# A hybrid decoder trunk: the first chunk's gated linear unit ahead of its attention, the next chunk's first projections beside it, and ScalarE swapping halves for the rotations

**Profiler page.** One profiled execution on the slowest core, in us unless ns is written; L12 is line 12 of the kernel. 1 busy time (PEld: TensorE's weight loads), 2 busy tenths in 40 slices (PEclk: granted clock), 3 DMA queues, 4 the chain that ended last, 5 costly groups with the idle time before them and its releaser, 6 DMA issues.

```text
span 1389.5 us, 27228 instructions; the slowest of 8 cores (1378.1 to 1389.5 us)
## 1 busy us (share of the span) xinstructions
PE 1122.5 (81%) x8496; PEld 503.8 (36%) x8496; DVE 941.6 (68%) x1242; ACT 896.7 (65%) x1447; POOL 604.8 (44%) x604
## 2 busy tenths in 40 slices
PE   2676878887887766889988998899889998887875
PEld 1322333333444334334344343343433433422222
DVE  3781364445455235489999998999989989888422
ACT  2343355445454332598898988988889889899422
POOL 2000062043151322365565555655655555555476
PEclk9998999999999988799999999999999999988899
DMA  9932350161150661520020100200202000000056
GB/s 206 187 62 51 79 170 17 47 188 39 39 162 9 176 124 46 122 32 1 2 32 2 27 7 1 32 2 1 32 1 32 2 1 1 2 1 2 30 197 196
DMA packets 58234, 82.02 MB, mean 59 GB/s; under 512 B 15568, under 2 KB 44496, under 8 KB 58096
## 3 DMA queue, kind: packets, MB, share of 16 engines
q1 hardware_dynamic: 40640, 61.06, 15.0%
q0 software_dynamic: 17456, 19.24, 9.6%
HBM read 70.04 MB, written 20.45 MB: 65 GB/s over the span
## 4 chain that ended last, share of the span: by engine, by line
PE 35%; DVE 18%; ACT 16%; issue 15%; POOL 7%; SPq 4%; DMA 3%; ACTq 1%; DVEq 1%; POOLq 0%
PE ps L667 7%; DVE arena L1382 6%; PE ps L836 5%; PE ps L829 5%; ACT ps L1152 4%; SPq L462 4%; ACT arena L1137 3%; DVE arena L1238 3%; ACT arena L1146 3%; PE ps L923 3%; PE ps L935 2%; PE ps L912 2%; POOL arena L642 2%; PE ps L889 2%; PE ps L786 2%
## 5 line engine op out<-in xcount | busy, mean ns | idle before, releaser
L621 POOL TENSOR_TENSOR arena<-arena 128x512 f32<-128x512 f32 (+1 forms) x296 | 373.2, 1261 | 320.9 <-DVE arena L1372 244.3
L1382 DVE TENSOR_TENSOR arena<-arena,ps 128x1024 bf16<-128x1024 f32 (+1 forms) x296 | 355.6, 1201 | 15.7 <-ACT ps L1152 13.8
L1137 ACT ACTIVATE arena<-ps 128x1024 f32<-128x1024 f32 x288 | 292.4, 1015 | 0.9 <-PE ps L895 0.9
L1372 DVE SCALAR_TENSOR_TENSOR arena<-arena 128x512 f32<-128x512 f32 (+1 forms) x296 | 229.6, 776 | 43.1 <-ACT arena L1137 38.1
L1152 ACT ACTIVATE ps<-ps 128x512 f32<-128x512 f32 (+1 forms) x296 | 170.8, 577 | 81.0 <-PE ps L912 43.8
L836 PE MATMUL ps<-arena 128*128 128x512 bf16 (+1 forms) x832 | 203.3, 371 | 10.3 <-DMA arena<-w 8.5
L667 PE MATMUL ps<-arena 128*128 128x512 bf16 (+3 forms) x840 | 179.1, 364 | 34.2 <-ACT arena L1059 16.6
L1146 ACT ACTIVATE arena<-arena 128x512 bf16<-128x512 f32 x288 | 178.9, 621 | 0.2
L935 PE MATMUL ps<-arena 128*64 128x256 bf16 x1152 | 132.8, 291 | 27.0 <-DVE arena L1382 18.7
L912 PE MATMUL ps<-arena 128*128 128x512 bf16 x288 | 112.5, 391 | 22.8 <-ACT arena L1146 22.4
L1184 DVE SCALAR_TENSOR_TENSOR arena<-ps,arena 128x512 f32<-128x512 f32 x66 | 46.5, 747 | 121.8 <-POOL arena L549 121.8
(11 more groups left out here) (125 smaller groups left out, 1395.4 us busy)
## 6 DMA issues: line engine op xcount, KB each, us to landing
arena<-x SPq DMA_DIRECT2D x32, 512.0 KB, 6.2
arena<-w POOLq DMA_DIRECT2D x13, 1024.0 KB, 14.3
hd<-arena SPq DMA_DIRECT2D x17, 512.0 KB, 3.0
arena<-hd SPq DMA_DIRECT2D x16, 512.0 KB, 4.3
out<-arena SPq DMA_DIRECT2D x16, 512.0 KB, 4.4
arena<-arena SPq DMA_DIRECT2D x32, 135.0 KB, 3.1
arena<-wout POOLq DMA_DIRECT2D x2, 2048.0 KB, 26.6
x1d<-arena SPq DMA_DIRECT2D x12, 256.0 KB, 2.9
```

Source lines behind the costliest of these rows:

```text
L621: e.tensor_tensor(out=sx[g % 2][0:p, :, 0:w], in0=e_sb[g % 4][0:p, :, 0, 0:w], in1=e_sb[g % 4][0:p, :, 1, 0:w], op=ALU.add).then_inc(s_s, 1)
L1137: e.activation(out=e_sb[g % 4], in_=zs.rearrange('p (s r q) -> p s r q', s=2, r=2), func=AF.Exp).then_inc(s_e, 1)
L1372: e.scalar_tensor_tensor(out=eb[0:p, :, 1, 0:w], in0=eb[0:p, :, 0, 0:w], scalar=1.0, in1=eb[0:p, :, 1, 0:w], op0=ALU.add, op1=ALU.mult).th ...
L1382: e.tensor_tensor(out=out, in0=e_sb[g % 4][0:p, :, :, 0:w], in1=X.unsqueeze(2).to_broadcast([p, 2, 2, w]), op=ALU.mult).then_inc(s_a, 1)
```

**Timings so far.**

| what | value |
|---|---|
| median of three runs | 1390.09 us |
| the profiled execution: its time, its span | 1391.11 us, 1389.5 us |
| granted TensorE clock, mean of the slowest core | 0.940 |
| PE, DVE, ACT, POOL busy over the span | 1122.5, 941.6, 896.7, 604.8 us |
| 62 to 90 us: PE, DVE, ACT busy | 19.25, 24.76, 8.99 us |
| 90 to 101 us: PE, DVE, ACT busy | 9.45, 6.10, 8.19 us |
| 101 to 108 us: PE, DVE, ACT busy | 6.59, 3.56, 2.85 us |
| 108 to 121 us: PE, DVE, ACT busy | 0.00, 1.04, 1.46 us |

**Computes.**

```python
def apply_rope(x, pos):          # heads of 64, halves of 32
    x1, x2 = xf[..., :half], xf[..., half:]
    return jnp.concatenate([x1 * cos - x2 * sin, x2 * cos + x1 * sin], axis=-1)

def swa_conv_mixer(h, pos, w_in, sinks, conv_w, conv_b, ln_g, ln_b, w_pw2, w_out):
    q, k, v, g_a, glu_in, g_b = _split(h @ w_in, AB_SPLITS)
    q, k = apply_rope(q, pos), apply_rope(k, pos)          # heads split off first
    a = sliding_window_sink_attention(q, k, v, sinks).reshape(b, l, SWA_WIDTH) * jax.nn.silu(g_a)
    u = glu_in[..., :CONV_CHANNELS] * jax.nn.sigmoid(glu_in[..., CONV_CHANNELS:])
    c = jax.nn.silu(layer_norm(causal_depthwise_conv(u, conv_w, conv_b), ln_g, ln_b))
    c = (c @ w_pw2) * jax.nn.silu(g_b)
    return jnp.concatenate([a, c], axis=-1) @ w_out
```

**Modification.** The slots of iteration -1 are laid out anew (34 in place of 32): chunk 0's b and a projections in slots 10 to 17, ga in 18 to 21, the transposes of chunk 1 in slots 11, 13, 15 and 17, attention in slots 22 to 33 with chunk 1's k, V and q projections in slots 22, 23, 25, 27, 29 and 31. The parts of `w0` are loaded in the new order. For chunks 0 and 1 ScalarE copies the four groups of 32 partitions of a projection from PSUM into `ropeB` with the halves changed over, and VectorE does one product of 128 partitions on them and a subtraction.

```diff
--- before.py
+++ after.py
@@ -23,7 +23,7 @@
 
 C_K, C_V, C_Q, C_GLU, C_GA, C_GB = 0, 1, 2, 6, 14, 18
 
-W0_PARTS = [(0, 2), (2, 6), (14, 18), (6, 10), (10, 14), (18, 22)]
+W0_PARTS = [(0, 2), (2, 6), (6, 10), (10, 14), (14, 18), (18, 22)]
 K_ID, K_TRI, K_COMP, K_ONES, K_ONE, K_ID32 = 0, 128, 256, 384, 512, 576
 K_SBM = 608
 LT = T - PAD
@@ -88,7 +88,7 @@
     return PAD if c == 0 else 0
 
 
-ATT0 = 14
+ATT0 = 22
 
 
 def slot_conv(c):
@@ -173,7 +173,7 @@
 def nslots(it):
 
     if it < 0:
-        return 32
+        return 34
     return slot_out(it) + 2 * CH[it][1] if it < NCH else 11
 
 
@@ -184,12 +184,12 @@
     kvq = [('k', 0), ('V', 0)] + [('q', i) for i in range(4)]
     units = [(x, i) for i in range(4) for x in 'ba']
     if it < 0:
-        for t, item in enumerate([('T', b) for b in range(4)] + kvq + [('ga', i) for i in range(4)] + kvq):
+        for t, item in enumerate([('T', b) for b in range(4)] + kvq + units + [('ga', i) for i in range(4)]):
             slots[t].append(item)
         for k in range(4):
-            slots[10 + k].append(('T', 4 + k))
-        for t, item in enumerate(units):
-            slots[ATT0 + 8 + t].append(item)
+            slots[11 + 2 * k].append(('T', 4 + k))
+        for t, item in zip([0, 1, 3, 5, 7, 9], kvq):
+            slots[ATT0 + t].append(item)
     elif it < NCH - 1:
         if it == 0:
             for i in range(4):
@@ -339,7 +339,7 @@
 
         xfirst = [xin[0], xin[1], hres[1], hres[2]] + [xsecond[:, i, :] for i in range(4)]
         ptmp = [A.f32(512) for _ in range(2)]
-        ths = [ptmp[0]] + [og] * (NCH - 1)
+        th = og
         xs1 = [A.bf16(D) for _ in range(2)]
         x1s = [A.bf16(D) for _ in range(2)]
         junk = A.bf16(D)
@@ -392,6 +392,7 @@
 
         s_pk, s_pv, s_pq, s_pb, s_pa, s_pga, s_pgb = (sem('s_pk'), sem('s_pv'), sem('s_pq'), sem('s_pb'), sem('s_pa'),
                                                       sem('s_pga'), sem('s_pgb'))
+        s_turn = sem('s_turn')
         s_rope, s_radd, s_v, s_th, s_u, s_halo, s_ga, s_gb = (sem('s_rope'), sem('s_radd'), sem('s_v'), sem('s_th'), sem('s_u'),
                                                               sem('s_halo'), sem('s_ga'), sem('s_gb'))
 
@@ -1042,8 +1043,20 @@
                 e.activation(out=cact[:, i, 0:n], in_=zn[i % 2][:, 0:n], func=AF.Silu, scale=vecs[:, V_LNG + i:V_LNG + i + 1],
                              bias=vecs[:, V_LNB + i:V_LNB + i + 1]).then_inc(s_cact, 1)
 
+            def turn(c, r, bk):
+
+                n = dims(c)[3] - dims(c)[2]
+                ac.wait_ge(s_pk if r == 0 else s_pq, c + 1 if r == 0 else 4 * c + r)
+                ac.wait_ge(s_radd, 5 * c + r)
+                for q in range(4):
+                    src = 32 * (q ^ 1)
+                    m_ = e.activation(out=ropeB[32 * q:32 * q + 32, 0:n], in_=bank(bk)[src:src + 32, 0:n], func=AF.Copy)
+                m_.then_inc(s_turn, 1)
+
             def main_work(it, s, kind, i):
                 c = main_chunk(it, s, kind)
+                if kind in 'kq' and c < 2:
+                    turn(c, 0 if kind == 'k' else i + 1, MAIN_BANK[it, s, kind, i])
                 if kind not in ('V', 'b', 'ga', 'gb'):
                     return
                 b0, nb, lo, nt = dims(c)
@@ -1056,7 +1069,7 @@
                     ac.wait_ge(s_pb, 4 * c + i + 1)
                     ac.wait_ge(s_u, 4 * c + i)
                     ac.wait_ge(s_mixa, b0)
-                    e.activation(out=ths[c][:, 0:nt - lo], in_=bank(bk)[:, 0:nt - lo], func=AF.Tanh, scale=0.5).then_inc(s_th, 1)
+                    e.activation(out=th[:, 0:nt - lo], in_=bank(bk)[:, 0:nt - lo], func=AF.Tanh, scale=0.5).then_inc(s_th, 1)
                 elif kind == 'ga':
                     ac.wait_ge(s_pga, 4 * c + i + 1)
                     ac.wait_ge(s_og, b0)
@@ -1193,7 +1206,7 @@
                 dv.wait_ge(s_av, n + 1)
                 dv.wait_ge(s_esink, 1)
                 dv.wait_ge(s_mixa, n)
-                dv.wait_ge(s_u, 4 * (c + 1) if c else 0)
+                dv.wait_ge(s_u, 4 * (c + 1))
                 dv.wait_ge(s_ga, 4 * c + 4)
                 e.tensor_tensor(out=den[:, 0:4 * w].rearrange('p (i q) -> p i q', i=4),
                                 in0=bank(7)[:, 0:4 * w].rearrange('p (i q) -> p i q', i=4),
@@ -1232,18 +1245,23 @@
                 dv.wait_ge(d_cs, 16 * (c + 1))
                 dv.wait_ge(s_radd, 5 * c + r)
                 dv.wait_ge(s_cact, 4 * (c - 1) if c >= 2 else 0)
+                if c < 2:
+
+                    dv.wait_ge(s_turn, 5 * c + r + 1)
+                    dv.wait_ge(s_zk, 1)
+                    e.tensor_tensor(out=ropeA[:, 0:n], in0=bank(bk)[:, 0:n], in1=cs[:, 0, lo:lo + n], op=ALU.mult)
+                    e.tensor_tensor(out=ropeB[:, 0:n], in0=ropeB[:, 0:n], in1=cs[:, 1, lo:lo + n], op=ALU.mult).then_inc(s_rope, 1)
+                    dv.wait_ge(s_rope, 5 * c + r + 1)
+
+                    dst = kT[:, 512 * c + lo:512 * c + lo + n] if r == 0 else qTs[c][:, r - 1, lo:lo + n]
+                    e.tensor_tensor(out=dst, in0=ropeA[:, 0:n], in1=ropeB[:, 0:n], op=ALU.subtract).then_inc(s_radd, 1)
+                    return
                 e.tensor_tensor(out=ropeA[:, 0:n], in0=bank(bk)[:, 0:n], in1=cs[:, 0, lo:lo + n], op=ALU.mult)
                 for q in range(4):
                     src = 32 * (q ^ 1)
                     m_ = e.tensor_tensor(out=ropeB[32 * q:32 * q + 32, 0:n], in0=bank(bk)[src:src + 32, 0:n],
                                          in1=cs[src:src + 32, 1, lo:lo + n], op=ALU.mult)
                 m_.then_inc(s_rope, 1)
-                if c < 2:
-
-                    dv.wait_ge(s_rope, 5 * c + r + 1)
-                    dv.wait_ge(s_zk, 1)
-                    dst = kT[:, 512 * c + lo:512 * c + lo + n] if r == 0 else qTs[c][:, r - 1, lo:lo + n]
-                    e.tensor_tensor(out=dst, in0=ropeA[:, 0:n], in1=ropeB[:, 0:n], op=ALU.add).then_inc(s_radd, 1)
 
             def gained(dst, bk, gcol):
                 return e.tensor_tensor(out=dst, in0=bankbf(bk).rearrange('p (k n) -> p k n', k=8),
@@ -1288,7 +1306,7 @@
                     dv.wait_ge(s_pa, 4 * c + i + 1)
                     dv.wait_ge(s_th, 4 * c + i + 1)
                     dv.wait_ge(s_halo, c + 1)
-                    e.scalar_tensor_tensor(out=ubuf[:, i, 30:30 + n], in0=ths[c][:, 0:n], scalar=1.0, in1=bank(bk)[:, 0:n],
+                    e.scalar_tensor_tensor(out=ubuf[:, i, 30:30 + n], in0=th[:, 0:n], scalar=1.0, in1=bank(bk)[:, 0:n],
                                            op0=ALU.add, op1=ALU.mult).then_inc(s_u, 1)
                 elif kind == 'P':
                     evict(0, i, bk)
```

**Outcome.** The kernel now needs 0.79% less time.

| | before | after |
|---|---|---|
| time of the profiled execution | 1391.11 us | 1378.38 us |
| span of its slowest core | 1389.5 us | 1376.7 us |
| ratio of the times, 95% interval | | 0.9921 (0.9901 to 0.994) |
| granted TensorE clock, slowest core | 0.940 | 0.936 |
| the convolution of chunk 0 starts, median of the eight cores | 120.7 us | 109.5 us |

The changed kernel is faster by 0.8%. The ratio leaves out two runs in which the cores of one die had a lower granted clock, 0.87 to 0.90 against 0.94 (1411 and 1414 us).

The account below looks back on a forecast made before the run. The shifted copies hold the convolution before the change, the attention's last exponential after it; the start moves from 121.0 to near 105 us, and 1390.1 - 16 + 1 gives 1375. Predicted 1375.5 us, range 1370 to 1383.

Parts of the forecast that it names:

- TensorE's idle stretch before the convolution was the wait for the shifted copies: First layer's start: TensorE idle from 107.6 to 121.0 us; SyncE's 16 copies, some 0.65 us each, alone hold the convolution.
- When the parts before the attention end: Chunk 0: rotations end near 53 us, the last unit product near 69, the gate projections near 75.
- When the copies are in place, about 83 us: Chunk 0's shifted copies, 13 us from product to convolution, are in place by about 83 us under the attention, costing nothing.
- no engine is full where the change acts: At the start of the first layer, where the change acts, no engine is full.
- sharing the rotation between two engines makes the attention stretch better: Rotation of 512 columns: VectorE 2.1 us, ScalarE 2.0, before about 4.3 on VectorE; single one 4.4, stretch better shared.
- the forecast's sum for the stretch: Attention: ScalarE's exponentials, reciprocals and copies about 25 us, with waits 28 to 31, so attention ends between 103 and 107.
- the one buffer makes the two engines take turns: Rotations: `ropeB` is single, so ScalarE and VectorE take turns and a single rotation gets no shorter, 4.4 us.
- the forecast's 16 us for both together: Chunk 0's convolution starts near 105 us in place of 121.0; 16 us is taken off the time.
- the rest of the program shifts by the same time, less a microsecond or so: After the convolution's start: the program is unchanged and shifts, less one microsecond or so: 1390.1 - 16 + 1 gives 1375.
- narrow copies might cost 1.3 us each and eat the gain: Strongest way to no gain: ScalarE's forty copies at 1.3 us add some 30 us, time 1400; slower overall had 0.03.

**Why the prediction came out as it did.**

Main cause, as measured: the kernel gained some 11 us, the ratio is 0.9921 (0.9901 to 0.994), and this is the difference of two effects. The new order of slots alone gave about 20 us (ratio 0.9853; the convolution of chunk 0 starts at 101.5 us in place of 120.7). Changing the halves over on ScalarE (the swap, below) took about 9 of them back (with it the convolution starts at 109.5 us), and alone in the old slots it made the kernel slower, ratio 1.0101 (1.0061 to 1.0141).

**That TensorE's idle stretch before the convolution was the wait for the shifted copies: right.** In the kernel before, SyncE issued 16 copies of `ubuf` after the last unit product, from 108.5 us, and the convolution began at 121.0. With 4 copies of the same bytes the kernel took 0.9961 of its time and the convolution came 4.4 us earlier. In the changed kernel the same edit moved nothing: the copies are issued from 69.2 to 81.4 us, under the attention.

**When the parts before the attention end: right.** The end of chunk 0's rotations was put at 53 us, that of the last unit product (VectorE's product of a b and an a projection) at 69 and that of the last attention gate at 75. The trace of the slowest core has 53.0, 69.0 and 75.4. These numbers include ScalarE's changes of tables, which the forecast put down to the first two units; the trace has five loads of 1.28 us between 52.9 and 63.9 us, beside the first three.

**When the copies are in place, about 83 us: too early.** They land 7 to 10 us after their issue beside the weight loads, not 2.3, so that the last is in place at 89.2. With the attention ending at 109 this cost nothing.

**That no engine is full where the change acts: wrong for VectorE.** In the kernel before it was busy for 24.8 of the 28 us from 62 to 90. With the new order alone it was busy for 25.1 of 27.6 between the last gate and the convolution, and TensorE's last wait there, 3.52 us, was for it. So there was a reason to relieve VectorE; the swap relieved it at a higher price.

**That sharing the rotation between two engines makes the attention stretch better: wrong, and the step that failed.** The forecast said that one rotation gets no shorter but that the stretch as a whole is better shared out, with the convolution near 105 us. It came at 109.5, and with the rotations left on VectorE at 101.5. The swap adds 12 us to ScalarE in that stretch (13.2 to 25.1 us busy) to take 9.5 from VectorE (25.1 to 15.6). ScalarE already had every block's exponentials: TensorE's products with V wait for them, and so do its next scores, which go into the banks that they read. From the last gate to the convolution the stretch takes 33.5 us with the swap and 27.6 without (medians of eight cores); this is 5.9 of the 8.4 us by which the swap delays the convolution. Of the rest 1.2 us is chunk 0's rotations (23.8 against 22.6 us) and 1.3 lies between them and the last gate. With the swap kept for chunk 1 alone the kernel took 1376.6 us, and the attention stretch 33.6. In the forecast's sum for the stretch the term that was too small is ScalarE's waits: 3 to 6 us were allowed and there were 8.6 (33.7 us with 25.1 busy). The busy time came out as summed, 25 us, although four copies take 2.39 us and not 2.0 (the row that the forecast scaled from, 0.51 us for 400 columns, gives 2.6 without overlap). The largest wait is plain in the changed kernel's trace. TensorE's rows there, block 1's last product with V and the projection of q behind it:

```profile
86.93 0.64 PE L744 MATMUL ps<-arena 128*64 128x512 bf16 x2 [3.08 <-ACT arena L1009]
87.93 2.96 PE L668 MATMUL ps<-arena 128*128 128x512 bf16 x8
```

The exponential of block 1 stood behind four copies until 85.67 us; TensorE, waiting for it, could not start the next q projection, which was free to run, until 87.93; that projection ran at half clock, 1.2 GHz of 2.4 (2.96 us for eight matmuls of 512 columns), and ScalarE, idle for 4.25 us, had to wait for it before the next copies at 91.04. With the slots alone the same exponential starts at 82.04 and the projection at 83.85, at full clock:

```profile
82.04 1.11 ACT L1009 ACTIVATE arena<-ps,arena 128x1024 bf16<-128x1024 f32 x1
```

```profile
83.85 1.92 PE L668 MATMUL ps<-arena 128*128 128x512 bf16 x8
101.98 1.60 PE L787 MATMUL ps<-arena 128*32 128x400 bf16 x32
```

How much of this is the clock can be read from the cores of the changed kernel. Seven of the eight were granted half clock for 3.4 us at this place and take 33.4 to 33.7 us from the last gate to the convolution. Core 5 was not, after the same 3.08 us of idleness on TensorE: its q projection takes 1.92 us, and its stretch 32.1.

```profile
88.00 1.92 PE L668 MATMUL ps<-arena 128*128 128x512 bf16 x8
```

So about 1.5 of the 5.9 us go with the half clock, and 4.5 remain without it. A second piece stands at the stretch's end. The last four copies (104.31 to 106.71 us) are ahead of the last exponential in ScalarE's queue, so the convolution waits for 2.4 us of a rotation whose result it does not read. With the rotations on VectorE the last one runs on beside the convolution, which starts at 101.98:

```profile
99.60 2.79 DVE L1249 TENSOR_TENSOR arena<-ps,arena 32x512 f32<-32x512 f32 x4
102.50 0.69 DVE L1257 TENSOR_TENSOR arena<-arena 128x512 bf16<-128x512 f32 x1
```

**That the one buffer makes the two engines take turns: right for chunk 0, of no weight in the attention.** With two buffers for the copied halves in place of one, chunk 0's five rotations took 19.8 us in place of 23.8 and the time fell to about 1374 us, but the attention stretch stayed at 33.4 us. There ScalarE's queue and TensorE's order are what counts.

**The arithmetic of the layout.** Before, 6.9 us of projections and 13.4 us of idleness stood on TensorE between the attention's last product and the convolution, 20.3 us together, and all of it can go when the units stand first. The forecast did not add these two up; it set the new start from a sum of ScalarE's work and came to 16. With the slots alone nothing stands between the two, the attention ends where it did (70.3 us after the first projection, before 70.0), and the gain is 20 us. So the forecast's 16 us for both together stand against 20 for the layout and some 9 taken back by the swap, which it had counted as a help. The two errors partly cancelled, and that 1375.5 us came so near to 1378.4 is in part luck.

**That the rest of the program shifts by the same time, less a microsecond or so: right, and the microsecond was hardly lost.** The convolution came some 11 us earlier (120.7 to 109.5, medians) and the time, by the ratio, 11.0.

**That narrow copies might cost 1.3 us each and eat the gain: this did not come.** They took 0.60 us each.

Not settled: why TensorE's granted clock was at half in the first a projection of the gated unit (2.83 us) on five cores of the changed kernel and on two of the slots alone, and at full (1.51) on others. It is not the whole of the 1.3 us between the rotations and the last gate: the two cores of the changed kernel that had full clock in this and the next projection took as long as the rest, because the first unit product waited for a Tanh that stood behind chunk 0's last copies. Which share of the remaining 4.5 us in the attention is ScalarE's busy time and which is order in the queues was not tried apart; a kernel with the copies moved behind the exponentials was not run.

**What to carry to other kernels.**

When a change bundles a new order with a new split of work, cost each by itself: here the order gave 20 us and the split cost 9. Before moving work from the fullest engine to an emptier one, see who waits on the receiver's queue: here the engine that runs every step's exponentials in order passed part of the added 12 us to TensorE, and TensorE's queue passed it to work that was ready, so that the stretch grew by 6. An estimate of a stretch from one engine's busy time needs its waits from a stretch of the same pattern, here 34 us for 25 busy.

**What the runs showed of the hardware.**

- Four copies of 32 partitions on ScalarE took 2.39 us with 512 columns and 2.02 with 400, 0.60 and 0.50 each; copies of 128 partitions took 0.60 and 0.51. On VectorE four products of 32 partitions and 512 columns took 2.79 us, one of 128 partitions 0.69. An operation cut in four by partitions cost four times as much on either engine.
- The issue of 16 small transfers on SyncE took some 10 us for 2.3 us of landing. The Trainium skill's page "DMA: Bandwidth & Descriptors", section "Issuing engines are not separate DMA queues", calls the time to initiate a DMA usually small relative to the DMA itself. For one transfer the trace agrees, 0.60 us of issue against 2.3 to landing; but the issues stood one after another on one engine, and the sixteen together were the larger part of the wait. With a quarter of the issues about 5 us of 7.8 came back, as the last landing grew from 2.31 to 5.01 us.
- The same 16 copies land 2.3 to 2.5 us after their issue where no other queue moves data, and 7.2 to 9.8 beside the weight loads.
- Half clock for 3.4 us of the attention went with a stretch longer by some 1.5 us (33.4 to 33.7 us on seven cores against 32.1 on the one without).
